# Head norm of prompt chunk 5 and of the samples: moved behind the last two sample state updates

### What is the reference?

```python
def _headnorm(h, g):
    y = h * lax.rsqrt(jnp.mean(h * h, axis=-1, keepdims=True) + EPS)
    return y * g.astype(jnp.float32)
...
        num = jnp.einsum('bhls,bshe->blhe', s, vc) + jnp.einsum('bhl,bhed,blhd->blhe', w_inter, C, qc)
        den = jnp.sum(s, axis=-1) + w_inter * jnp.einsum('bhd,blhd->bhl', n, qc)
        den = jnp.maximum(jnp.abs(den), jnp.exp(-m_t))
        h = num / den.transpose(0, 2, 1)[..., None]
...
        C_new = a_prev[..., None, None] * C + jnp.einsum('bhs,bshe,bshd->bhed', ws, vc, kc)
        n_new = a_prev[..., None] * n + jnp.einsum('bhs,bshd->bhd', ws, kc)
...
    hm = _headnorm(hm, mh_norm).reshape(Bn, T, D_MLSTM).astype(x.dtype)
    b_out = (jax.nn.sigmoid(o) * hm) @ w_mlstm_out
```

### What does the change do?

`normalise("ps")`, which normalises prompt chunk 5 and the samples together, is no longer called by VectorE right after the update of prompt chunk 5, but after the update of the samples with i = 7. Every other call of `normalise` stays where it was, and no other engine's program changes.

```diff
                     sums.add()
-                    normalise("ps" if i == 5 else "p")
+                    if i != 5:
+                        normalise("p")
                 elif stage == 2:
                     e, j0, m = pair_of(i)
                     for j, (bank, full, free, use) in enumerate(((bank_x, x_full, x_free, xu), (bank_y, y_full, y_free, yu)), j0):
...
                     if i == 4:
                         sums.add()
+                    if i == 7:
+                        normalise("ps")
                 elif stage == 3:
```

### Where does the old version spend its time?

The page is one execution under the profiler, slowest core; times in us unless marked ns, Lnnn a source line. Parts: engine busy times, 40 slices in busy tenths (PEclk is TensorE's granted clock), DMA queues, the critical chain, the costliest instruction groups (busy, mean ns, idle before and its releaser), DMA issues.

```text
span 3041.4 us, 42533 instructions
## 1 busy us (share of the span) xinstructions
PE 2906.8 (96%) x17487; PEld 2820.1 (93%) x17487; DVE 1512.5 (50%) x2513; ACT 631.9 (21%) x824; POOL 153.2 (5%) x259
## 2 busy tenths in 40 slices
PE   5899999999987999999999999999899999999995
PEld 4799999999987998998998998999799999999995
DVE  6133333333357865854954945753443333333336
ACT  3111111111123122222222133331121111111112
POOL 0000000000000703003003000000000000000000
PEclk8999999999998999999999999999999999999998
DMA  6312122111112122212212214223101111111111
GB/s 236 138 70 69 69 69 74 70 69 69 69 43 78 58 54 66 96 47 80 82 47 82 87 65 140 86 94 123 42 29 48 41 48 41 41 48 41 41 48 59
DMA packets 83119, 217.39 MB, mean 71 GB/s; under 512 B 28352, under 2 KB 28480, under 8 KB 82496
## 3 DMA queue, kind: packets, MB, share of 16 engines
q1 hardware_dynamic: 83000, 215.86, 20.7%
q10 hardware_dynamic: 8, 0.00, 0.0%
HBM read 184.03 MB, written 31.81 MB: 71 GB/s over the span
## 4 chain that ended last, share of the span: by engine, by line
PE 91%; DVE 5%; DVEq 2%; issue 1%; ACT 0%; DMA 0%; SPq 0%; ACTq 0%
PE slots L676 84%; PE bank_x L928 1%; DVE work L1352 1%; DVE work L1361 1%; PE bank_x L769 1%; PE bank_x L902 1%; DVEq L1376 1%; PE slots L789 1%; DVE w_lo L1314 1%; PE bank_x L892 0%; PE bank_y L905 0%; DVEq L1405 0%; PE bank_y L882 0%; PE bank_y L780 0%; PE bank_y L929 0%
## 5 line engine op out<-in xcount | busy, mean ns | idle before, releaser
L676 PE MATMUL slots<-u_hi,w_hi 128*128 128x364 f32 (+1 forms) x4032 | 919.0, 336 | 25.6 <-DVE u_lo L1385 14.1
L676 PE MATMUL slots<-u_lo,w_hi 128*128 128x364 f32 (+1 forms) x4032 | 893.9, 330 | 0.0
L676 PE MATMUL slots<-u_hi,w_lo 128*128 128x364 f32 (+1 forms) x4032 | 891.2, 330 | 0.0
L676 PEld LDWEIGHTS slots<-u_hi,w_hi 128*128 128x128 f32 x4032 | 696.4, 190 | 56.8 <-issue 49.8
L676 PEld LDWEIGHTS slots<-u_hi,w_lo 128*128 128x128 f32 x4032 | 704.2, 189 | 0.0
L676 PEld LDWEIGHTS slots<-u_lo,w_hi 128*128 128x128 f32 x4032 | 703.0, 189 | 0.0
L1314 DVE TENSOR_TENSOR w_lo<-w_raw,w_hi 128x1024 fp32r<-128x1024 f32 x220 | 269.6, 1226 | 445.5 <-ACT w_hi L1020 445.1
L1020 ACT ACTIVATE w_hi<-w_raw 128x1024 fp32r<-128x1024 f32 x220 | 232.0, 1055 | 756.5 <-PE slots L676 746.2
L1319 DVE SCALAR_TENSOR_TENSOR y<-glu,w_dw,y 128x1024 f32<-128x1024 f32 x240 | 302.2, 1300 | 10.4 <-issue 0.9
L1319 DVE SCALAR_TENSOR_TENSOR x<-slots,m_g,x 128x728 f32<-128x728 f32 x368 | 257.7, 742 | 0.2 <-issue 0.2
L1417 DVE TENSOR_TENSOR work<-work,slots 128x1092 f32<-128x1092 f32 x44 | 56.9, 1292 | 399.9 <-PE slots L676 399.6
(11 more groups left out here) (253 smaller groups left out, 1740.9 us busy)
## 6 DMA issues: line engine op xcount, KB each, us to landing
w_raw<-w_units_dram SPq DMA_DIRECT2D x220, 512.0 KB, 3.5
ada<-ada_units_dram SPq DMA_DIRECT2D x64, 512.0 KB, 6.1
st<-state_dram SPq DMA_DIRECT2D x32, 257.0 KB, 4.7
C_s_out<-st SPq DMA_DIRECT2D x32, 257.0 KB, 5.3
x_keep<-x SPq DMA_DIRECT2D x1, 4368.0 KB, 12.7
ga_keep<-th SPq DMA_DIRECT2D x8, 546.0 KB, 5.9
gb_keep<-th SPq DMA_DIRECT2D x8, 546.0 KB, 6.5
th<-gb_keep SPq DMA_DIRECT2D x8, 546.0 KB, 4.8
```

The source lines that it names most:

```text
L676: last = pe.matmul(slots[:, s, g, 0:b - a], w_of(w), r[:, k, a:b], start=(k == 0 and q == 0), stop=(k == K - 1 and q == 2))
```

### How fast was the old version?

| | |
|---|---|
| time, median of 3 runs | 3043.61 us (3040.87 to 3044.27) |
| profiled execution, its time / its span | 3043.16 us / 3041.4 us |
| TensorE matmul (PE) busy | 2906.8 us, 96% |
| VectorE (DVE) busy | 1512.5 us, 50% |
| ScalarE (ACT) busy | 631.9 us, 21% |
| mean granted TensorE clock | 0.98 |
| chain that ended last | PE 91%, DVE 5%; projection matmuls (L676) 84% |

### What was expected?

TensorE, 96% busy, was taken to bound the kernel. 4.4 us of waits removed plus 0.75 us of clock less 1.2 us of new waits, about 4 us off 3043.6 us, gave 3039.6 us, within 3035.0 and 3044.0 us 8 times in 10.

### What happened to the run time?

Change in run time: -0.15%.

| | before | after |
|---|---|---|
| time, median of 20 runs each | 3043.43 us (3039.88 to 3046.57) | 3038.86 us (3035.95 to 3041.86) |
| ratio of the times, 95% interval | | 0.9985 (0.9979 to 0.9991) |
| span of the profiled execution | 3041.4 us | 3036.4 us |
| TensorE matmul (PE) busy | 2906.8 us | 2903.1 us |
| VectorE (DVE) busy | 1512.5 us | 1512.7 us |

The kernel became 4.57 us faster, 0.15% (95% interval 2.7 to 6.4 us). TensorE runs the same instructions in the same order, VectorE the same ones in another order. In the first three heads VectorE's order after the update of prompt chunk 5 is now: weight split, sample 6, sample 7, norm. Before it was: norm, weight split, sample 6, sample 7. (The weight split is VectorE's instruction of line L1314, which forms the low part of a weight unit.)

What follows compares the result with a forecast made beforehand.

Steps and rivals of the forecast that it cites:

- 4.4 us of waits would go: TensorE's update of sample 7 waits three times for VectorE to empty sample 6's banks; these 4.4 us should go.
- the late norm makes the closing of chunk 5: At TensorE's closing of chunk 5, a new wait of about 0.3 us in each of four heads, 1.2 us in all.
- a low clock hangs on the first head's wait: Behind the first head's stall, clock 0.67: if the stall caused it, another 1.5 us returns; half was counted, 0.75 us.
- VectorE would catch up before the read-out of chunk 6: Behind the new wait at chunk 5's closing, VectorE catches up before chunk 6's read-out; no further cost counted.
- The strongest way to the other side: Late norm delays chunk 6's opening and read-out, some 1.5 us per head, and stalls lower the clock: about 3046 us.
- the likeliest case: Whole kernel's time staying within 0.2% of before, given a chance of 0.73.

### Why was the prediction right, and where a step was off?

Forecast were 3039.6 us, within 3035.0 and 3044.0, a gain of about 4 us from 4.4 us of waits removed, 0.75 us for the clock and 1.2 us of new waits; measured were 3038.86 us, 4.57 us or 0.15% less than before (2.7 to 6.4 us). The main cause is that TensorE, which is 96% busy, no longer stands still for 1.54, 1.31 and 1.60 us, 4.4 us together, in the first three heads. Those were waits of its state update of sample 7 (i = 7 in the diff) until VectorE had emptied the two PSUM banks of sample 6 (i = 6).

- **That 4.4 us of waits would go: right, though not for the norm alone.** The forecast has VectorE empty sample 6's banks "only behind the head norm". VectorE had two pieces of work ahead of sample 6, the head norm of 4.3 us and a weight split of 1.2 us (L1314, which forms the low part of a weight unit). The first head before, from the norm's last instruction to the emptying of the first bank:

```profile
1195.16 0.62 DVE L1698 TENSOR_SCALAR tin_s<-hn_s,small 128x256 f32<-128x256 f32 x1
1195.70 1.21 DVE L1314 TENSOR_TENSOR w_lo<-w_raw,w_hi 128x1024 fp32r<-128x1024 f32 x1
1196.84 0.47 DVE L1319 SCALAR_TENSOR_TENSOR st<-st,ap_all,bank_x 128x257 f32<-128x257 f32 x1
```

  With the norm put behind sample 7 no wait is left there. Either piece would have done: with the norm in its old place and only the split put behind sample 6, the waits fell to 0.41, 0.17 and 0.43 us, and the kernel took 3037.37 us against 3042.37 us, as good as the change. The last head agrees: its split stands behind sample 6 already, and it had no wait before:

```profile
1861.93 0.47 DVE L1319 SCALAR_TENSOR_TENSOR st<-st,ap_all,bank_y 128x257 f32<-128x257 f32 x1
1862.32 1.22 DVE L1314 TENSOR_TENSOR w_lo<-w_raw,w_hi 128x1024 fp32r<-128x1024 f32 x1
```

  The norm was not the cause by itself; the wait was the length of the queue, less what TensorE could do meanwhile.

- **That the late norm makes the closing of chunk 5, TensorE's transposes of the normed rows, wait about 0.3 us in each of four heads, 1.2 us: near in sum, off in its parts.** It came to 0.47, 0.43 and 0.46 us in three heads and nothing in the fourth, 1.4 us. The forecast took the norm of the first head, 3.8 us to the prompt's rows, for all of them; behind sample 7 it took 4.0 us in the first head (1196.59 to 1200.59) and 3.4 us in the last (1858.80 to 1862.18), where GpSimd was idle (that GpSimd's work lengthens the norm was not tested). With one refinement step less in the late norm, which makes its rows useless but shortens it, the three waits went, and TensorE's time from the update of chunk 5 to the read-out of chunk 6, summed over the heads, fell by another 1.96 us; the kernel gained 6.5 us (4.3 to 10.3) instead of 4.6 us. So the late norm costs 1.4 us in waits and about 2.0 us with what hangs on them; the three waits that the change removed cost more than their length too, 4.7 us for 4.4 (14.62, 14.40 and 14.66 us before, at the full clock, against 13.00 us in each of these heads without any wait).

- **That a low clock hangs on the first head's wait, half of 1.5 us: the term was mis-sized and put in the wrong place.** It rested on one execution. The forecast counted 0.75 us. In three traces of the kernel before the lower clock followed one of the three waits each time: in the first head, in the third, in the second, with a granted clock of 0.62, 0.60 and 0.72 in the 3.5 us behind the wait, and about 1.55 us lost (in the first head TensorE took 16.17 us from its update of prompt chunk 5 to its read-out of chunk 6, against 14.61 to 14.63 us in the executions in which the same wait came without the low clock). So the term was about 1.5 us in each of these executions, not half of it, and it belongs to any of the three waits. The change takes it away because it takes away all three. That the wait brings the lower clock is argued from a count: it followed three of the twelve such waits in five traces, and came in none of the 20 heads' stretches without one, in eight traces. The burst of transfers, for which the forecast halved the term, does not bring it alone: in the last head after the change TensorE ran 5.40 us without a pause at a DMA share of 0.89 and a clock of 1.00 (window, busy us of PE, PEld, DVE, ACT and POOL with counts, granted clock, DMA share, GB/s):

```profile
1857.00:1862.40 5.40, 5.40 (x38) 4.72 (x37) 3.21 (x15) 1.39 (x4) 0.00 (x0) 1.00 0.89 294
```

  The Trainium skill bears on this in "TensorE: Matmul & The Clock Gate", section "What's actually happening": the window in which the chip judges activity is "free-running". That would fit a drop that follows now this wait, now that one; no row here shows the window.

- **That VectorE would catch up before the read-out of chunk 6: right.** From the closing to the read-out TensorE took 1.74 us (1200.74 to 1202.48), against 1.71 us in the kernel before (1204.45 to 1206.16), and no wait stands there.

The strongest way to the other side, that the late norm would hold up the read-out by some 1.5 us a head and lower the clock there, did not come: after the change the granted clock was 1.00 around all four closings.

The sum with the measured sizes is 4.4 + 1.55 - 1.4, about 4.6 us; TensorE's time from the update of chunk 5 to the read-out of chunk 6, summed over the four heads, was 58.42 us in the mean of three executions before and 54.00 us after, which gives 4.4 us; the runs gave 4.57 us. That these agree so closely is in part luck, as the interval of the runs is 2.7 to 6.4 us. A change of 0.15% stays below a bound of 0.2%, as forecast for the likeliest case.

What stays open: which of the three waits brings the lower clock in an execution, and in how many executions one does. The same wait of 1.52 to 1.54 us in the first head came once with it and three times without, with a burst of transfers behind it each time (share 0.85 to 0.92). With the new place in the first head alone the kernel gained 0.35 us (3.3 us faster to 2.1 us slower), with it in the other heads alone 2.5 us (0.3 to 5.8); in neither trace did the lower clock follow the waits that were left. Together these are less than the 4.57 us of the change, within their intervals, so the times don't show that the heads add up. Nor was the lower clock elsewhere in the kernel followed, and it differs between executions: the mean granted clock of the span was 0.980 in the three traces of before and 0.979 to 0.983 in the five of changed kernels.

### What carries over to other kernels?

Where the bounding engine waits for buffers that another engine empties, add up the other engine's queue from the last buffer release to this one, and move whatever is needed last out of it; here 1.2 us moved did as well as 4.3 us. Then look up the deadline of the work that was moved: it went from one wait into a smaller one, and the profile of before gave both (when the norm could start and how long it takes, against when the closing comes). A short wait of TensorE can cost about twice its length through the clock (here in 3 of 12 cases), and one trace doesn't tell where: take two or three executions before putting a number on it.

### What did the runs show of the hardware?

Waits of TensorE of 1.29 to 1.79 us at its update of sample 7, in stretches that were otherwise dense with matmuls, were followed by the lower clock in 3 of 12 cases, and cost about 1.55 us more when they were; the nine waits under 0.5 us there and at the closing of chunk 5 never were, nor were the 24 waits of 0.93 to 1.31 us at a later opening of a chunk (L892) in the eight traces. The granted clock before the drop was 1.00 in all three cases.

A longer standstill brought it every time: at the end of the last head TensorE waits 2.1 us, closes a chunk in 0.4 to 0.6 us and waits 3.3 us more, in every kernel here. In all eight traces the granted clock in the 4.5 us behind this was 0.50 to 0.68.
